# Expert choice in a two-layer product-key block: gates and slot turning moved ahead of the last early tile

## The edit

TensorE leaves the last early tile for later: behind the last but one it waits for the normalised gates, turns keys and gates into PSUM banks 4 to 6 (before: 0 to 2), and then multiplies the last tile. The three holding matmuls (six rows of the trace) are gone, and the last turn is unrolled. ScalarE takes the exponentials behind the Gelu of the first tile of the last turn. VectorE copies the number row into PSUM bank 7 in the choosing stage, and no longer in the scatter stage, where it had bank 4.

```diff
--- before.py
+++ after.py
@@ -2172,18 +2172,18 @@
                     use(i, s)
                     score(i + (s - 1) // RAW, (s - 1) % RAW)
             score(HC // RAW - 1, RAW - 1)
-            with pe.Fori(HC // RAW, last_turn + 1) as i:
+            with pe.Fori(HC // RAW, last_turn) as i:
                 for s in range(RAW):
                     use(i, s)
-
+            for s in range(RAW - 1):
+                use(last_turn, s)
             pe.wait_ge(scores_used, HC + RAW)
-            hold_clock(k, 7, 3)
-            pe.wait_ge(kept, n_tiles + RAW)
             pe.wait_ge(gate_step, 5)
             for n, x in enumerate((k.key_i, k.key_j, k.gates)):
                 for b in range(TB):
-                    last = nc.tensor.transpose(k.ps[:, n, b * P:(b + 1) * P], x[:, b * SLOTS:(b + 1) * SLOTS], k.const("ident"))
+                    last = nc.tensor.transpose(k.ps[:, RAW + n, b * P:(b + 1) * P], x[:, b * SLOTS:(b + 1) * SLOTS], k.const("ident"))
             last.then_inc(turned, 1)
+            use(last_turn, RAW - 1)
 
         @block.scalar
         def _(act):
@@ -2214,8 +2214,9 @@
                 if s + SPLIT < RAW:
                     high(last_turn, s)
                 keep_early(last_turn, s)
-            act.wait_ge(gate_step, 1)
-            nc.scalar.activation(k.gates[:, :], k.gates[:, :], ACT.Exp).then_inc(gate_step, 1)
+                if s == 0:
+                    act.wait_ge(gate_step, 1)
+                    nc.scalar.activation(k.gates[:, :], k.gates[:, :], ACT.Exp).then_inc(gate_step, 1)
 
         @block.vector
         def _(dve):
@@ -2316,9 +2317,10 @@
             dve.wait_ge(gate_step, 4)
             nc.vector.tensor_tensor(gates, gates, k.gate_sum[:, :].unsqueeze(2).broadcast_to([P, pairs, TOPK]),
                                     ALU.mult).then_inc(gate_step, 1)
+            nc.vector.tensor_copy(k.ps[:, 2 * RAW - 1, 0:NK], k.const("iota")).then_inc(gate_step, 1)
             dve.wait_ge(turned, 1)
             for n, x in enumerate((k.slot_i, k.slot_j, k.slot_gate)):
-                nc.vector.tensor_copy(x[:, :], k.ps[:, n, 0:SEQ]).then_inc(slots_ready, 1)
+                nc.vector.tensor_copy(x[:, :], k.ps[:, RAW + n, 0:SEQ]).then_inc(slots_ready, 1)
 
 
 def scatter_stage(k):
@@ -2328,7 +2330,7 @@
     nc, lot, lots, late = k.nc, 4, 4, NK - EARLY
     turns_all = SEQ // (lots * lot)
     on_act = 1
-    iota_psum = k.ps[:, lots, 0:NK]
+    iota_psum = k.ps[:, 7, 0:NK]
     iota = iota_psum.unsqueeze(1).broadcast_to([P, lot, NK])
     token = lambda i, n: (i * lots + n) * lot
 
@@ -2345,8 +2347,8 @@
         for n in range(lots - lag, lots):
             keep(turns_all - 1, n)
 
-    with stage(nc, "one_hot", "gated", "spread", "copied", "weighted", "iota_kept", "distance", "act_hot") as (
-            block, one_hot, gated, spread, copied, weighted, iota_kept, distance, act_hot):
+    with stage(nc, "one_hot", "gated", "spread", "copied", "weighted", "distance", "act_hot") as (
+            block, one_hot, gated, spread, copied, weighted, distance, act_hot):
 
         @block.vector
         def _(dve):
@@ -2364,8 +2366,6 @@
                 nc.vector.tensor_tensor(early, early, k.ps[:, n, :].rearrange("p (t j) -> p j t", t=lot)[:, 0:EARLY, :],
                                         ALU.mult).then_inc(weighted, 1)
 
-            nc.vector.tensor_copy(iota_psum, k.const("iota")).then_inc(iota_kept, 1)
-            dve.wait_ge(iota_kept, 1)
             dve.sem_inc(weighted, lots)
             lagged(dve, one_hots, weigh_early, 2)
```

## The computation

```python
SEQ, D_MODEL = 256, 1024
PEER_HEADS, PEER_NKEYS, PEER_SUBDIM, PEER_TOPK = 8, 128, 128, 16

def peer_ffn(xn, wq, sub_keys, u_tab, v_tab):
    ...
    q = jnp.matmul(xt, wq).astype(jnp.float32).reshape(t, PEER_HEADS, 2, PEER_SUBDIM)
    scores = jnp.einsum('thcd,hcnd->thcn', q, sub_keys.astype(jnp.float32))
    sv, si = lax.top_k(scores, PEER_TOPK)
    cand_s = (sv[:, :, 0, :, None] + sv[:, :, 1, None, :]).reshape(t, PEER_HEADS, PEER_TOPK * PEER_TOPK)
    ...
    best_s, best_p = lax.top_k(cand_s, PEER_TOPK)
    idx = jnp.take_along_axis(cand_i, best_p, axis=-1)
    gate = jax.nn.softmax(best_s, axis=-1)
    ...
        act = jnp.einsum('td,thkd->thk', xb, u_tab[ib])
        wgt = jax.nn.gelu(act) * gb
        return jnp.einsum('thk,thkd->td', wgt, v_tab[ib])
```

## Where the time went without the edit

| | before |
|---|---|
| time, median of 3 | 3497.53 us (3495.62 to 3498.39) |
| the profiled execution: own time, span | 3506.59 us, 3504.6 us |
| granted TensorE clock over the span | 0.975 |
| busy share: PE, PEld, DVE, ACT, POOL | 96%, 83%, 70%, 50%, 15% |
| Gelu of the last two early tiles starts, first layer | 1681.22 and 1684.10 us |
| the same, second layer | 2746.14 and 2749.02 us |
| holding matmuls (L225), first layer | 1683.90 us, 2.10 us long |
| copy of the number row (L2367), first layer | 1689.91 us, 0.29 us long |
| first one-hots (L2358), first and second layer | 1690.36 and 2755.27 us |
| scatter matmuls (L2391), both layers | 147.4 us busy, 44.2 us idle before them |

### Its profile

How to read it: one execution, slowest core, us unless ns; L and a number is a source line. 1 busy time by engine, 2 the same in 40 slices (tenths; PEclk the granted TensorE clock), 3 DMA queues, 4 the chain that set the end, 5 groups by cost and what they waited for, 6 DMA issues and landing times. The chain is left out here.

```text
span 3504.6 us, 65061 instructions
## 1 busy us (share of the span) xinstructions
PE 3354.6 (96%) x20528; PEld 2904.9 (83%) x20528; DVE 2441.5 (70%) x4853; ACT 1766.0 (50%) x3349; POOL 522.1 (15%) x428
## 2 busy tenths in 40 slices
PE   7999999999989998999899999999999889999999
PEld 6757777778769998889778999998789778999998
DVE  5557776767566775569776777766659777777776
ACT  4443243333356655646654444544656664445444
POOL 0000000000000001548620000000648630000000
PEclk8989999999999998999999999999999999999999
DMA  5115444435125554335035555555335135555554
GB/s 189 55 55 180 150 144 131 145 109 177 63 62 178 160 179 151 114 121 173 19 131 187 186 186 186 186 189 178 120 109 168 48 101 186 186 186 188 187 187 156
DMA packets 139222, 508.81 MB, mean 145 GB/s; under 512 B 15968, under 2 KB 16352, under 8 KB 138208
## 3 DMA queue, kind: packets, MB, share of 16 engines
q1 hardware_dynamic: 138384, 504.56, 44.2%
q10 hardware_dynamic: 720, 2.71, 0.2%
HBM read 506.16 MB, written 1.05 MB: 145 GB/s over the span
## 5 line engine op out<-in xcount | busy, mean ns | idle before, releaser
L286 ACT ACTIVATE split<-ring 128x512 fp32r<-128x512 f32 (+1 forms) x1700 | 1061.8, 628 | 1400.8 <-PE ps L217 1332.6
L293 DVE TENSOR_TENSOR split<-ring,split 128x512 fp32r<-128x512 f32 (+1 forms) x1404 | 956.9, 686 | 643.1 <-ACT split L286 622.5
L217 PE MATMUL ps<-h2T,split 128*128 128x256 f32 x7776 | 984.7, 284 | 6.7 <-DVE gates L2006 4.7
L217 PEld LDWEIGHTS ps<-h2T,split 128*128 128x128 f32 x7776 | 967.3, 192 | 28.7 <-DVE gates L2006 5.1
L217 PE MATMUL ps<-split,chunk 128*128 128x512 f32 x3072 | 735.3, 391 | 4.6 <-DVE chunk L2535 2.6
L293 POOL TENSOR_TENSOR split<-ring,split 128x512 fp32r<-128x512 f32 x296 | 388.8, 1328 | 2253.4 <-ACT split L286 2247.4
L217 PEld LDWEIGHTS ps<-split,chunk 128*128 128x128 f32 x3072 | 563.9, 188 | 115.8 <-DVE chunk L2535 3.8
L217 PE MATMUL ps<-hT,split 128*128 128x512 f32 (+1 forms) x3504 | 635.6, 341 | 9.5 <-DVE split L293 5.8
L217 PEld LDWEIGHTS ps<-hT,split 128*128 128x128 f32 x3504 | 536.9, 188 | 106.1 <-DVE hT L529 13.0
L2391 PE MATMUL ps<-ring 128*128 128x128 f32 x1024 | 147.4, 289 | 44.2 <-POOL ring L2379 27.7
L217 PE MATMUL ps<-act_chunk,split 128*128 128x512 f32 (+1 forms) x1056 | 186.1, 337 | 0.0
(11 more groups left out here) (349 smaller groups left out, 3156.3 us busy)
## 6 DMA issues: line engine op xcount, KB each, us to landing
ring<-peer_uv SPq DMA_DIRECT2D x456, 512.0 KB, 3.5
ring<-w_up SPq DMA_DIRECT2D x88, 512.0 KB, 3.6
ring<-w_choose SPq DMA_DIRECT2D x88, 512.0 KB, 3.5
ring<-w_mixing SPq DMA_DIRECT2D x68, 512.0 KB, 3.5
ring<-w_merge SPq DMA_DIRECT2D x64, 512.0 KB, 4.3
ring<-w_down SPq DMA_DIRECT2D x44, 512.0 KB, 3.6
mix_row_ring<-w_mod SPq DMA_DIRECT2D x40, 512.0 KB, 3.6
ffn_row_ring<-w_mod SPq DMA_DIRECT2D x40, 512.0 KB, 4.1
```

What stands on the lines that cost most here:

```text
L217: ins = nc.tensor.matmul(out, lhsT(a), rhs(b), start=first and n == 0, stop=last and n == len(PASSES) - 1)
L286: self.nc.scalar.activation(self.split[:, s % SPLIT, 0, cols], self.ring[:, s, cols], ACT.Copy).then_inc(self.high_ready, 1)
L293: (ops or self.nc.vector).tensor_tensor(self.split[:, s % SPLIT, 1, cols], self.ring[:, s, cols], self.split[:, s % SPLIT, 0, cols].bitcas ...
```

## Measured

The kernel needs nearly the same time, 0.43% less.

| | before | after |
|---|---|---|
| time, median of 14 runs each | 3497.96 us (3487.53 to 3505.97) | 3484.46 us (3474.65 to 3492.52) |
| ratio after / before | | 0.9957, 95% interval 0.9945 to 0.9968 |
| span of the profiled execution | 3504.6 us | 3479.0 us |
| granted TensorE clock over the span | 0.975 | 0.981 |

The change made the kernel faster by 0.43%, some 15 us (the interval says 11 to 19; the two medians differ by 13.5).

A forecast was written before the change was run, and what follows sets the result against it. A serial tail behind the last early tile's Gelu was taken to bound the kernel where the change acts. Twice 4.4 us, 8.8 us off 3497.5, gave 3488.8 us, range 3485.3 to 3492.3.

The forecast's parts named there:

- the direction: Whole kernel: faster by over 0.2% (below 3490.5 us) at 0.72, within 0.2% at 0.25, slower at 0.03.
- the main mechanism: Before the scatter stage: all of the serial tail but the last tile and the switch moves under work that runs anyway.
- What was forecast of this chain: Last early tile to first one-hots, both layers: one-hots start near 1685.95 instead of 1690.36, 4.4 us earlier.
- the stage switch: Ahead of the first one-hots: 0.5 to 0.6 us, with no copy of the number row behind it.
- the new load of Gelu's table: ScalarE, last tile: its first half is rounded 1.1 us later, but nothing waits; PE wants the second half after 1683.
- VectorE's three normalising steps: Behind the moved exponentials: they start near 1678.1 and end near 1679.7, before PE leaves the last tile but one.
- The rival of the forecast, a slower clock: Scatter: without holding matmuls a tenth of 147 us of matmuls runs at half speed; about 3504 us; slower: 0.03.

## Afterwards

### Why the forecast had the direction and the main mechanism right and the size wrong

**The main cause.** In the kernel before, the gates' exponentials stood behind the last early tile's Gelu on ScalarE, and VectorE, TensorE and VectorE again had to follow one after another before the scatter stage could start. The change moved that chain under the last two tiles. From VectorE's subtraction that makes the gates' differences to the scatter stage's first one-hots it took 19.1 us before and 14.3 us after, in both layers: 9.5 us of the gain. With only the turning (TensorE's six transposes of keys and gates) put behind the last tile again the stretch was 15.1 us; with the exponentials put back as well it was 19.4 and 19.3 us, and the kernel's time could not be told from that before (ratio 0.9991, 0.9976 to 1.0007). So the exponentials' place is worth 4.3 us a layer, the turning's place 0.8 us, and the copy of the number row in the choosing stage 0.3 us. With the exponentials late the missing holding matmuls (products that only keep TensorE busy) cost 0.5 to 0.7 us of this again.

**What was forecast of this chain** was 4.4 us a layer, and 4.75 was measured. The forecast put exponentials, normalising and transposes under running work, held the last tile's Gelu back by 0.87 us (0.64 measured), took 0.5 to 0.6 us for the stage switch (0.49 measured), and took the new load of Gelu's table as harmless to the weights' rounding; no wait of TensorE on a weight of that tile appeared. VectorE's three normalising steps were put at 1.6 us and took 2.2, under TensorE's products, so it cost nothing. The mechanism of this step held, and its size fell short by 0.7 us over both layers.

**The step that failed: table loads were counted only inside the choosing stage.** The forecast said that ScalarE pays one more table load, back to Gelu, and stopped there. But the table that was loaded last stays in force. In the scatter stage ScalarE uses absolute value, Relu and copy, and no load stands ahead of them in either kernel. The first function in the experts stage that needs its own table is the Gelu of the first late tile. In the kernel before the exponentials' table was the last one loaded, so 1.28 us of loading stood between the product of the first late tile (one that is left to the experts stage) and its Gelu, and the next product, on TensorE's path, waited 0.99 us, once in each layer. In the changed kernel Gelu's table is already there, and the stall is gone. Both directions were tried: with one early Gelu of a single column in the experts stage of the kernel before, the stall vanished in both layers; with one such exponential in the changed kernel it came back in both. That is 2.0 us left out of the sum, and with the 0.7 us above it makes 11.5 us where 8.8 were forecast. In the second layer the whole runs speak for it too: from the scatter stage's first one-hots on, the three kernels with the load took 749.0 to 750.1 us, and the three without it 748.1 to 748.2. The Trainium skill, "ScalarE: Activation LUTs", "Table sets: the hidden batching unit", says that cheap functions are in every set. The scatter stage agrees, with no load ahead of its functions in either kernel. Yet the same traces have 26 loads of 1.28 us ahead of a rounding copy, some in the loop of early tiles before its last turn. So whether a load stands at a place is read from the trace.

**The rival of the forecast, a slower clock** (holding matmuls gone, scatter stage slower, about 3504 us), did not come true. TensorE's granted clock over the first 20 us of the scatter stage was 0.85 before and 0.91 after, and 1.00 over the following 80 us in both. TensorE's idle time just ahead of the scatter's first products is shorter now, 3.0 us behind the last tile; it was 4.0 us behind the transposes.

**The range was too narrow for how runs scatter.** It rested on three runs within 2.8 us. In 31 further runs the unchanged kernel took 3489.7 to 3515.3 us. Much of it is decided early: in the six profiled executions the gates' differences of layer 1, up to which all code is the same, came between 1651.6 and 1672.4 us, and the granted clock from 30 to 60 us was between 0.50 and 0.89. Behind those differences the three kernels with late exponentials took 1830.1 to 1833.3 us to the end, and the three with early ones 1820.0 to 1821.4. By the traces the time would be 3497.96 - 11.5 = 3486.5 us, inside the range and 2 us above the measured median. So the loads left out explain why the gain was larger than forecast, but not the last 2 us, which put the median 0.8 us outside the range.

**What stays open.** The traces account for 11.5 us, and the interval of the gain is 11 to 19. In the first layer the stall's end-to-end worth is not shown, since unchanged code between the layers varied as much from trace to trace. For the changed kernel with the exponentials' table loaded again the interval (11 to 26 us of gain) does not hold the 9.5 us that its trace gives. Whether that is chance or something that these traces do not show, such as another frequency of early clock falls, was not settled.

### What to carry to other kernels

When work is moved on ScalarE, follow which function table stays loaded, past the end of the stage, up to the next function that needs one; a load that leaves the path can be worth as much as a step of the move (1 us here in each layer, beside 4.75 us for the whole move and 0.8 us for the turning). When a serial tail hangs on one small operation at the end of a loop, look for an earlier iteration at which its inputs are ready. Here they were ready 12.3 us before the exponentials' table load in the kernel before, and 4.2 us before it in the changed kernel; no run tried a slot still earlier. Compare two traces by stretches between landmarks, since the spans differed by 25.6 us and only 11.5 of it came from the change.

### What the runs showed of the hardware

- VectorE's multiplication of the gates by the inverse sums took 1.40 us in the changed kernel and 0.42 before, the same operation on 128x256 elements; with the exponentials put back late it took 0.42 again. It now runs while GpSimd subtracts (1666.38 to 1669.10). The Trainium skill, "GPSIMD Engine Reference", "Key points", names contention with VectorE's instructions of two SBUF inputs, and the trace agrees: 0.98 us more, which cost nothing here, since it ended at 1667.96 and TensorE started its transposes only at 1668.71.
- TensorE's six transposes took 0.85 us when holding matmuls had run up to 1.55 us before them (granted clock 1.00) and 1.37 to 1.51 us after 3.5 us of idling without them (granted clock 0.50). So the three holding matmuls, which looked free under a wait, were worth 0.5 to 0.7 us a layer in the kernel before.
- A switch of the table cost 1.32 us on ScalarE in the kernel before, from the end of the Gelu (1684.48) to the start of the exponential (1685.80), with a load of 1.28 us between them.
